# Down weights of the experts issued from ScalarE's queue instead of SyncE's

**Profiler page.** How to read it: one execution, slowest core, us unless ns; L and a number is a source line. 1 busy time by engine, 2 the same in 40 slices (tenths; PEclk the granted TensorE clock), 3 DMA queues, 4 the chain that set the end, 5 groups by cost and what they waited for, 6 DMA issues and landing times.

```text
span 1543.6 us, 19254 instructions
## 1 busy us (share of the span) xinstructions
PE 1369.8 (89%) x7875; PEld 1021.0 (66%) x7875; DVE 750.2 (49%) x1397; ACT 464.0 (30%) x926; POOL 23.4 (2%) x47
## 2 busy tenths in 40 slices
PE   6999999998999977766789999999999998667775
PEld 5778888866889743332368878887578886333434
DVE  6887877568821420200239869675885224000003
ACT  3633676352101310200034337753410032100101
POOL 4000000000000000000010000000000000000000
PEclk9999999999999988998899999999999999988997
DMA  9444443521375469999955455554125744999992
GB/s 255 127 124 134 140 134 116 148 96 63 110 249 187 137 250 414 412 412 414 404 150 158 122 137 137 137 130 148 58 79 181 258 164 167 413 414 414 412 403 92
DMA packets 191163, 328.12 MB, mean 213 GB/s; under 512 B 48709, under 2 KB 135315, under 8 KB 183774
## 3 DMA queue, kind: packets, MB, share of 16 engines
q1 hardware_dynamic: 188528, 324.09, 60.1%
q0 software_dynamic: 1472, 1.57, 0.5%
q10 hardware_dynamic: 1070, 1.15, 0.2%
HBM read 325.75 MB, written 1.05 MB: 212 GB/s over the span
## 4 chain that ended last, share of the span: by engine, by line
PE 68%; DMA 20%; DVE 7%; ACT 2%; issue 1%; ACTq 1%; SPq 0%; DVEq 0%
PE psum L1637 45%; DMA wide<-in_moe_w_up 20%; PE psum L2054 6%; PE psum L1704 2%; PE psum L1998 2%; PE psum L1865 1%; PE psum L1729 1%; PE psum L1881 1%; PE psum L1932 1%; PE psum L1691 1%; PE psum L2079 1%; PE psum L1900 1%; PE psum L1740 1%; PE psum L2044 1%; PE psum L1753 1%
## 5 line engine op out<-in xcount | busy, mean ns | idle before, releaser
L1637 PE MATMUL psum<-hT,ring 128*128 128x256 f32 x2464 | 542.5, 380 | 1.7 <-DVE hT L1127 1.7
L1637 PEld LDWEIGHTS psum<-hT,ring 128*128 128x128 f32 x2464 | 463.2, 189 | 77.1 <-issue 13.9
L2054 PE MATMUL psum<-wide,arena 128*32 128x512 f32 x512 | 89.5, 863 | 79.3 <-DMA wide<-in_moe_w_up 79.3
L1542 DVE TENSOR_TENSOR arena<-arena,psum 128x256 f32<-128x256 f32 x16 | 9.7, 609 | 241.1 <-ACT arena L923 241.1
L2054 PEld LDWEIGHTS psum<-wide,arena 128*32 128x32 f32 x512 | 20.1, 151 | 148.0 <-DMA wide<-in_moe_w_up 92.6
L1637 PE MATMUL psum<-wide,ring 128*128 128x256 f32 x512 | 113.0, 379 | 0.0
L640 ACT ACTIVATE arena<-psum 128x512 f32<-128x512 f32 (+2 forms) x76 | 41.2, 553 | 220.9 <-PE psum L1637 165.9
L1637 PEld LDWEIGHTS psum<-wide,ring 128*128 128x128 f32 x512 | 96.6, 190 | 14.2 <-issue 1.6
L2054 PE MATMUL psum<-gates,arena 128*32 128x512 f32 x512 | 64.6, 650 | 36.4 <-DMA gates<-in_moe_w_up 35.0
L1556 DVE COPY rope_t<-psum 128x512 f32<-128x512 f32 x16 | 11.1, 691 | 153.9 <-PE psum L2072 153.9
L923 ACT ACTIVATE arena<-psum 128x256 f32<-128x256 f32 x16 | 6.1, 383 | 250.9 <-PE psum L2054 250.9
(11 more groups left out here) (355 smaller groups left out, 1785.5 us busy)
## 6 DMA issues: line engine op xcount, KB each, us to landing
ring<-in_w_in SPq DMA_DIRECT2D x64, 1024.0 KB, 5.9
ring<-in_moe_w_down SPq DMA_DIRECT2D x50, 1024.0 KB, 17.5
gates<-in_moe_w_gate SPq DMA_DIRECT2D x16, 2048.0 KB, 20.6
gates<-in_moe_w_up SPq DMA_DIRECT2D x16, 2048.0 KB, 25.3
wide<-in_moe_w_gate SPq DMA_DIRECT2D x16, 2048.0 KB, 18.9
wide<-in_moe_w_up SPq DMA_DIRECT2D x16, 2048.0 KB, 23.5
ring<-in_s_w_glu SPq DMA_DIRECT2D x8, 1024.0 KB, 5.0
ring<-in_w_mix_out SPq DMA_DIRECT2D x8, 1024.0 KB, 5.1
```

Source lines behind the costliest of these rows:

```text
L1637: ins = pe.matmul(out, w[:, k, c0:c0 + m], rhs[:, k, :], start=k == 0, stop=k == nk - 1)
L2054: ins = pe.matmul(psum[rows, b, :].rearrange("p (a c) -> p a c", a=2), hg[:, h * (KT // 2) + k, rows], gu_page[page][:, e, :, k, :], start ...
```

**Starting point.**

| what | value |
|---|---|
| time, median of 3 runs | 1548.39 us (1548.05 to 1548.73) |
| profiled execution: its own time / its span | 1546.06 us / 1543.6 us |
| PE, DVE, ACT busy, share of the span | 89%, 49%, 30% |
| chain that ended last, by engine | PE 68%, DMA 20%, DVE 7%, ACT 2% |
| of it: DMA `wide<-in_moe_w_up` | 20% |
| queue q1 (SyncE's) | 324.09 MB, 60.1% of 16 engines |
| queue q10 (ScalarE's) | 1.15 MB, 0.2% |

**Task.**

```python
def hier_moe(h, w_group, b_group, w_expert, b_expert, w_gate, w_up, w_down):
    ...   # group by argmax, then the top 2 experts of the group -> combine[t, e]
    out = jnp.zeros_like(t)
    for g in range(N_GROUPS):
        sl = slice(g * EXP_PER_GROUP, (g + 1) * EXP_PER_GROUP)
        hid = jax.nn.silu(jnp.einsum('td,edf->tef', t, w_gate[sl])) * jnp.einsum('td,edf->tef', t, w_up[sl])
        out = out + jnp.einsum('tef,efd->td', hid * combine[:, sl, None], w_down[sl])
    return out.reshape(bsz, seqlen, d)
```

**Patch.** The loop that loads a quad's down weights becomes a shared helper. SyncE still issues the first quad's (and in layer 1 the second quad's). The others are issued by ScalarE after it has waited for the down product of the quad that used the page and has copied half of that product out of PSUM. The waits for `moe_down` in SyncE's loop go. In layer 1 the down weights of the last quad are now issued once the sixth quad's down product is done, without waiting for SyncE to have issued the last high half.

```diff
+        def load_down(eng, l, q, half=slice(0, SLOT), signal=None):
+            for e in range(QUAD):
+                eng.dma_start(down_page(l, q)[e][:, half], down_of(l, QUAD * q + e)[:, half]).then_inc(signal or down_loaded[l][q % 2], 16)
+
+        def load_last_down(eng, l):
+            load_down(eng, l, QUADS - 1, slice(0, D))
+            load_down(eng, l, QUADS - 1, slice(D, 2 * D), last_down_loaded[l])
...
                 sp.wait_ge(*done(l, ("xa_v", 1)))
-                down(l, 0)
+                load_down(sp, l, 0)
...
-                    down(l, 1)
+                    load_down(sp, l, 1)
                 for q in range(1, QUADS):
                     sp.wait_ge(*moe_low(l, q))
                     gate_up(l, q, 0)
                     sp.wait_ge(*moe_gu(l, q))
                     gate_up(l, q, 1)
-                    if q == QUADS - 1:
-                        sp.wait_ge(*moe_down(l, q - 1 if l + 1 == DEPTH else q))
-                        down(l, q, slice(0, D))
-                        down(l, q, slice(D, 2 * D), last_down_loaded[l])
-                    elif l + 1 < DEPTH:
-                        sp.wait_ge(*moe_down(l, q))
-                        down(l, q)
-                    elif q < QUADS - 2:
-                        sp.wait_ge(*moe_down(l, q))
-                        down(l, q + 1)
...
                     sc.wait_ge(*moe_down(l, q + 1))
                     sc.activation(y_row[:, 0:512], psum[:, 2, :], ACT.Identity).then_inc(*act["y"].rise())
+
+                    ahead = q + (2 if l + 1 == DEPTH else 1)
+                    if ahead == QUADS - 1:
+                        load_last_down(sc, l)
+                    elif ahead < QUADS:
+                        load_down(sc, l, ahead)
```

More of the change, by code:

```diff
@@ L544, in gate_up @@
                     sp.dma_start(gu_page[h][:, :, j].rearrange("p e k c -> p e (k c)"), gate_up_of(w, l, q, h)).then_inc(*gu_loaded[h].rise())
-            def down(l, q, half=slice(0, SLOT), signal=None):
-                for e in range(QUAD):
-                    sp.dma_start(down_page(l, q)[e][:, half], down_of(l, QUAD * q + e)[:, half]).then_inc(signal or down_loaded[l][q % 2], 16)
             sp.dma_start(ident[:], a["c_ident"]).then_inc(x_loaded, 16)
```

**Predicted.** The prediction took the bytes, moving at 412 GB/s, to bound both expert stages. It added 8 us for layer 1 and 5 us for layer 0 to 1548.4 us, giving 1561 us, range 1551 to 1572 us.

**After the run.** The kernel now needs 1.2% more time.

The kernel became slower: 1567.99 us (median of 4 runs, 1565.23 to 1568.33) against 1548.22 us before (4 runs), a ratio of 1.0124 with a 95% interval of 1.0107 to 1.0142, or 19.8 us.

A forecast was written before the change was run, and what follows sets the result against it.

The forecast's parts named there:

- The bytes set the pace, and the pace stays: Both expert stages: transfers, not an engine, bound them at 412 GB/s; the change moves the same bytes, so no change.
- Within a stage, the sharing only shifts waiting about: Inside each expert stage: two queues sharing the rate only shift waits, since all bytes are needed; no loss before the end.
- Layer 1, 8 us: End of layer 1's expert stage: the last high half becomes the last to land, near 1511 us instead of 1502.8.
- Layer 0, half of 10 us: End of layer 0's expert stage: equal shares could stretch the last high half's remaining 12.7 us by 10; half taken, 5 us.
- The tail behind the last landing moves along: Layer 1, 1502.85 to 1511.52 us, up to the last down product: it shifts with the last high half's landing.
- ScalarE's issues cost little: Both expert stages: ScalarE issuing the down weights itself costs little, as it idles there; no size given.
- The other side: Both stage ends: SyncE's queue is served first, down weights take only gaps, time stays 1548 us; chance within 0.2% 0.11.

**Why the prediction was right in its direction and mechanism, and short in two sizes.**

The forecast was 1561 us, 13 us slower, with a range of 1551 to 1572; measured were 1568.0 us, 19.8 us slower.

**The main cause.** In each of the two expert stages the last 4 MB of down weights now travel beside or ahead of the last gate and up weights, on which the chain hangs, instead of behind them. In the profiled pair, which lies 22 us apart, the last high half lands 10.6 us later in layer 0 and 11.6 us later in layer 1, each counted from the start of its stage; 4 MB are 10.2 us at 412 GB/s. With only this last load on ScalarE's queue the kernel took 1565.1 us against 1547.5; with only this last load put back it took 1552.2 us; and with a single queue, but the last down weights issued ahead of the last high half, 1571.5 us. So the order at the end makes most of the loss, and the second queue is one way to change that order. The two queues have a small price of their own, about 4.7 us.

**The bytes set the pace, and the pace stays.** Right: the transfers ran at 413 GB/s in 1440 to 1480 us after, 412 before.

**Within a stage, the sharing only shifts waiting about.** That sharing in mid-stage costs nothing was nearly right. The chain waited 36 and 14 us in turn for the high halves instead of 23.5 each, and this came out nearly even. It has a small price that the prediction left out: at the end of a short cycle a queue can run dry. With the last load put back and all others on ScalarE's queue, 4.7 us remained, of which a gap in the transfers at 1480 to 1486 us shows 3.4 us and a later landing in layer 0 shows 0.7; the rest was not traced.

**Layer 1, 8 us.** The mechanism was right, the term too small: 11.6 us. The prediction expected the last high half to become the last load to land, and took 8 us as the distance from its landing (1502.8 us) to the end of all bytes (1511 us, reckoned at full pace). These are two kinds of time: after the change the bytes would end near 1523.4 us at full pace, but they thin out until almost 1525 us and the landing is seen at 1525.3 us, 1.9 us behind. The term should have been the bytes themselves, 10.2 us; a gap in the transfers at 1492 to 1496 us adds 1.2 us.

**Layer 0, half of 10 us.** This step failed in size. The prediction found that equal shares could stretch the remaining 12.7 us of the high half by up to 10 us, and halved that because the cycles would not be even. The runs show 10.6 us here, nearly the full amount: the last high half was issued at 735.7 us, the down weights came at 748.8 us, and at equal shares (532 and 537 packets in 755 to 765 us) nearly all of the down weights were through when it had landed: only 0.05 of their 4.19 MB were moved after 772 us. Even in the kernel that moved only the last load to ScalarE, whose cycles stayed even until then, it was 8.4 us. Halving had no row behind it.

**The tail behind the last landing moves along.** Right in sum, by luck. From the landing in layer 1 to the end of the span it was 40.8 us before and 40.9 after, but the part that the prediction named, up to the last down product, grew from 8.7 to 10.3 us. TensorE's product right behind the landing took 5.36 us instead of 3.69, at a granted clock of 0.69 on average, so in part at the lower level of 1.2 GHz, instead of 1.00 (2.4 GHz); a later product took 5.16 us instead of 6.70, at 0.71 instead of 0.55. The prediction had not looked at the clock.

**ScalarE's issues cost little.** Right: its busy time is 464.3 us against 464.0, and it needed 3.71 us for the eight issues of the last quad of layer 0 while it had nothing else to do.

**The other side**, that the chip serves SyncE's queue first and the time stays at 1548 us, did not come true: packets are taken in turn from both queues, 532 and 537 of them in 755 to 765 us.

**What to carry to other kernels.**

Where the transfers run at full rate, a second queue gives no bandwidth; it gives up the order of arrival, and order is what a queue of weights is for. Look at the last loads of such a stage: every byte that gets ahead of the one that the chain waits for costs its full transfer time, while in mid-stage most of it is given back. Price it as bytes over rate, landing against landing, and leave loads that are needed later behind in the same queue rather than hold them with a wait: with the last down weights behind in SyncE's queue the kernel took 1552.2 us, and with ScalarE holding them until the high half had landed 1557.3 us, with 4.1 us of transfer lost at the hand-over in layer 1.

**What the runs showed of the hardware.**

- Two busy queues take turns by packet and not by byte: 367 to 375 packets but 2.74 to 1.49 MB in 10 us where one side's packets are 8 KB and the other's 4 KB; 537 to 532 packets and 1.97 to 2.11 MB where both are 4 KB. The size of the rows decides the share.
- The last transfer of a stage does not end at full rate. In the changed kernel it moved 393 GB/s in 1522 to 1522.5 us, then 123 in 1523.5 to 1524 and 16 in 1524.5 to 1525, and was seen landed at 1525.3 us, 1.9 us after the time at which its bytes would have ended at 412 GB/s. Issuing the next loads only on such a landing cost 4.1 us of transfer at 412 GB/s, from 1508 to 1514 us.
- With two queues filled, the rate was 423 and 410 GB/s in two stretches of 10 us, against 412 in 40 us with one: no gain that lasts.
